# Decay sums of a Mamba-2 mixer: spread over the partitions by DMA instead of by TensorE

## The chip, the cores and the metric

One NeuronCore of a Trainium2 chip runs the whole layer in one launch. The metric is the time of one execution in microseconds (us) on the device. The kernel before takes 945.65 us, the median of three executions (943.99 to 947.36).

## The reference, cut to what matters

The reference is one layer of a decoder: a combined projection, a Mamba-2 mixer (32 heads, chunks of 128 positions), sparse attention, cross attention and a mixture of experts. 256 tokens, width 1024, everything in float32. The change touches only the decays of the mixer:

```
dt   = softplus(dt_raw + dt_bias);  a = -exp(a_log)
a_cs = cumsum(dt * a) over the 128 positions of a chunk         # per head
seg  = a_cs[t] - a_cs[s];  lmat = exp(seg) where s <= t, else 0
y_diag = (C[t].B[s] * lmat[t,s]) @ (x * dt)
```

For every head the kernel needs `a_cs[t]` of all 256 positions t, as a row, on each of the 128 partitions (the positions s), so that it can subtract `a_cs[s]`, which is one number per partition.

## The kernel before, in words

Five instruction streams are written by hand: SP issues the weight DMAs, PE (TensorE) multiplies, ACT (ScalarE) and DVE (VectorE) evacuate, split and compute, POOL (GpSimd) does elementwise products in SBUF. They meet only in counted semaphores, and the order on each engine is the order in the code. There is no planner.

Weights come in units of 1 MB (`units`, 128 partitions x 2048 numbers) through a ring of five raw buffers (`RING`): SP may issue unit n once PE has finished with unit n-5 (`wait_used`, L453 to L463; the loop at L525). Float32 products are made exact enough by splitting each operand in a high and a low part of type fp32r: ACT copies the unit to `hi_w` (L756), DVE subtracts it from the raw unit to `lo_w` (L1110), and PE makes three products for each k (L1684 to L1686). A step `fm_step` is 24 such products for 128 output columns.

The order of the big stages is: convolved columns and queries, the z columns (which run beside the attention softmax), the g columns (16 steps `g0` to `g15`, the gates), then `ao` and `so` (output projections of attention and mixer), the cross attention, and from about 500 us on the experts, whose weights stream in through places that earlier buffers have left.

The mixer's scan runs inside the g stage. For each pair of heads b = 0..15:

- `cumsum_rows(b)` (PE, L1897): two products that spread the running sums of heads 2b and 2b+1 over all partitions, into PSUM bank 4 or 5. The left operand is one column of `head_sel` (a matrix that picks a head's high and low row), broadcast; the right one is `acs_rows`, whose first 32 rows are the high parts of the running sums and whose rows 32 to 63 are the low parts (ACT L907, DVE L1250).
- `exponents(b)` (DVE, L1338): per head three `tensor_scalar` instructions of 128x128, add a bias per partition and take the minimum with 0 (L1348 to L1350). They read the row in PSUM and write `seg`, which lies in the region `work` of SBUF.
- `decays(b)` (ACT, L954): exp, in place.
- POOL L730: `mdec = seg * cbm`, one instruction per head of 128x384, both operands in SBUF.
- `state_sums(b)` (PE, L1869 and L1870): the weighted sums, into bank 6 or 7.
- `y_out(b)` (DVE, L1328), then `gate_y(b)` (POOL, L718, 128x256, both operands in SBUF), `square_y` and `gated_hi` (ACT) and `gated_lo` (DVE, L1335).

Everything is doubled: `exponents(b)` waits until POOL has read the decays of pair b-2, POOL waits for the weighted sums of pair b-2 before it writes `mdec`, and PE waits for `y_out(b-2)` before it reuses the bank. On PE the order within step b is `cumsum_rows(b+1)`, `fm_step(g_b)`, `state_sums(b-1)`; on DVE it is `exponents(b+1)`, `y_out(b-2)`, for even b the split of a unit (L1110), `gated_lo(b-5)`; on POOL it is the two products of pair b and then `gate_y(b-2)`. SP issues in this stage only one unit of weights per two steps (L543).

Of the kernel before, what the change touches and what calls it, by code (L numbers as in the profile page):

```python
# [24 lines left out]
F32 = mybir.dt.float32  # L25
# [37 lines left out]
def hybrid_block(nc, x, mem, norm_mix, w_in, conv_w, conv_b, dt_bias, a_log, d_skip, ssm_norm,  # L63
# [3 lines left out]
    with ctx:  # L67
        def sb(name, shape, dt=F32):
            return ctx.enter_context(nc.sbuf_tensor(name, shape, dt))
# [18 lines left out]
        def place(name, shape, region, dt=F32, skip=0):  # L88
# [28 lines left out]
        qiT = place("qiT", [P, 4, SEQ], "misc")  # L117
        k2 = place("k2", [P, SEQ], "misc", skip=4 * KB)
        ki2 = place("ki2", [P, SEQ], "misc", skip=5 * KB)
        acs_rows = place("acs_rows", [P, SEQ], "misc", F32R, skip=6 * KB)  # L120
        vwdT = place("vwdT", [P, SEQ], "misc", skip=7 * KB)
        dA_four = place("dA_four", [P, NT, 4, SSM_HEADS], "misc", skip=7 * KB)
        isc, selm, dist, caus = (place(n, [P, 384], "misc", skip=8 * KB + 1536 * i)
# [55 lines left out]
        cwrow = flat_cb[0:24, 0:512]  # L179
        prow = flat_cb[0:48, 768:896]  # L180
        sel2 = sb("sel2", [2, P])
        head_sel = sb("head_sel", [P, SSM_HEADS], F32R)
        drow = sb("drow", [2, 16])
        n_it = sb("n_it", [P, 3], I32)
        pos_all = place("pos_all", [P, NT, MAX_PASSES * EXPERTS + TURN], "misc", skip=18 * KB)
# [24 lines left out]
        xo_used = sem("xo_used")  # L210
        hi_done = sem("hi_done")
        lo_done = sem("lo_done")
        x_in = sem("x_in")
        x_tile = [sem(f"x_tile{i}") for i in range(NT)]
        gmix_in = sem("gmix_in")
        ident_ready = sem("ident_ready")
        tr_gain = sem("tr_gain")
        tr_hi = sem("tr_hi")
        mem_in = sem("mem_in")
        prm_in = sem("prm_in")  # L220
        gainf_in = sem("gainf_in")
        consts = sem("consts")
        pool_chain = sem("pool_chain")
        act_chain = sem("act_chain")
# [25 lines left out]
        pn_odd = sem("pn_odd")  # L250
        pt_ready, pt_evac, pv_ready, pv_evac = (sem(n) for n in ("pt_ready", "pt_evac", "pv_ready", "pv_evac"))
        zsilu, gsig = sem("zsilu"), sem("gsig")
        r_ready, seg_ready, dec_ready, m_ready, y_ready, y_used = (
            sem(n) for n in ("r_ready", "seg_ready", "dec_ready", "m_ready", "y_ready", "y_used"))
        yg_ready, sq_ready, ssq_mm, ssq_rows = (sem(n) for n in ("yg_ready", "sq_ready", "ssq_mm", "ssq_rows"))
        y_hi_done, y_lo_done = sem("y_hi_done"), sem("y_lo_done")
        pv_lo, mix_ready, mix_hi, mix_lo, xo_lo = (
# [215 lines left out]
        def _(sp):  # L473
# [37 lines left out]

            for i in range(NT):
                sp.dma_start(xres[:, i, :], x[0, P * i:P * i + P, :]).then_inc(x_tile[i], 16)
            sp.dma_start(g_mix, norm_mix[0, :].rearrange("(p t) -> p t", t=KT)).then_inc(gmix_in, 16)
            def over_raw(slot):

                wait_used(sp, max(n for n in range(len(units)) if slots_of(n)[0] == slot))
# [2 lines left out]
            def over_hi(slot):  # L520

                wait_used(sp, max(n for n in range(len(units)) if slots_of(n)[1] == slot))
                first_load(*OVER_HI[slot])

            for n, (name, src, k) in enumerate(units):  # L525
                if n == XO + 4:
                    for slot in range(XO + 2, XO + RING):
                        over_raw(slot % RING)
                    over_hi((XO + 2) % HI_RING)
                    sp.wait_ge(xs_ready, NT * X_HEADS)  # L530
                    first_load(*OVER_QX)
                if n == RING:
                    sp.wait_ge(evac_act, 1)
                    sp.dma_start(k2[HEAD:P, :], k2[0:HEAD, :]).then_inc(k_copied, 16)
                    sp.dma_start(ki2[0:HEAD, :], ki2[HEAD:P, :]).then_inc(k_copied, 16)
                if n >= RING:
                    wait_used(sp, before_of(n, RING))
                dst = raw_at(raw_w, n).rearrange("p (t n) -> p t n", t=k)
                if n < len(PIECES):
                    for d0, s0, w in PIECES[n]:  # L540
                        sp.dma_start(dst[:, :, d0:d0 + w], cols(w_in, s0, w)).then_inc(landed[n], 16)
                else:
                    sp.dma_start(dst, src).then_inc(landed_sem(n), 16)  # L543
                if n == 2:
                    for dst, src in small_dmas:
                        sp.dma_start(dst, src).then_inc(prm_in, 16)
                if name == "ao3":
                    sp.wait_ge(y_ready, 16)
                    for i in range(NT):
                        sp.dma_start(memx[:, i, :], mem[0, P * i:P * i + P, :]).then_inc(mem_in, 16)  # L550
                if name == "so4":

                    sp.wait_ge(proj_ready, STEP["g15"] + 1)
                    for i in range(NT):
                        sp.dma_start(xres[:, i, :], x[0, P * i:P * i + P, :]).then_inc(x_in, 16)
                if name == "mo00":
                    first_load(0)
                    first_load(1)
                    sp.wait_ge(tr_ready, 8)
                    first_load(2)  # L560
                    first_load(3)
                if name == "vx00":
                    sp.wait_ge(mix_ready, 8)
                    first_load(4)
                    first_load(5)
                if name == "xo00":
                    sp.wait_ge(tr_ready, 12)
                    first_load(8)
                    first_load(9)
# [169 lines left out]
        def _(act):  # L739
# [301 lines left out]
            for i in range(NT):  # L1041
# [7 lines left out]
            nc.scalar.activation(rt[:, 256:320], rt[:, 256:320], ACT.Exp).then_inc(rexp_done, 1)  # L1049
            act.wait_ge(rl_ready, NT)  # L1050
            act.dma_start(gain_f, norm_final.rearrange("(o d) -> o d", o=1).to_broadcast([P, D]))\
                .then_inc(gainf_in, 16)


            def silu_and_y_hi(used, left, root_next=False, first=False):
# [37 lines left out]
        def _(dve):  # L1093
# [72 lines left out]
            for i in range(NT):  # L1166
                dve.wait_ge(rstd_done, i + 1)
                ts_(xn0[:, i, :], xres[:, i, :], st[:, 2 + i:3 + i], None, ALU.mult).then_inc(xn_ready, 1)
            dve.wait_ge(gmix_in, 16)
            columns_of(0, g_mix, u_hi, u_lo, NT)  # L1170
            split_lo_through(2)
            dve.wait_ge(consts, 1)
            tt(head_sel[0:64, :], ident[0:64, 0:32], ident[0:64, 32:64], ALU.add)
            tt(head_sel[64:128, :], ident[64:128, 0:32], ident[64:128, 0:32], ALU.add)
            split_lo_through(UN["qi1"])
            dve.wait_ge(prm_in, 16 * N_PRM)
            dve.wait_ge(prm_tr, 1)
# [63 lines left out]
            def decay_biases():  # L1241

                dve.wait_ge(acs_ready, 1)
                ts_(bias3[:, 0, :], bank[6][:, 0:32], -1.0, None, ALU.mult)
                ts_(bias3[:, 2, :], bank[6][:, 32:64], -1.0, None, ALU.mult)
                nc.vector.tensor_copy(bias3[:, 1, :], bank[6][:, 64:96]).then_inc(acs_done, 1)
                dve.wait_ge(acs_done, 1)
                tt(bias3[:, 1, :], bias3[:, 1, :], bias3[:, 0, :], ALU.add).then_inc(acs_done, 1)
                dve.wait_ge(acs_hi, 1)
                tt(acs_rows[32:64, :], bank[6][32:64, 128:384], acs_rows[32:64, :].bitcast(F32), ALU.subtract)\  # L1250
                    .then_inc(acs_done, 1)


            dve.wait_ge(prm_ready, 3)
# [81 lines left out]
                    .then_inc(y_lo_done, 1)  # L1336

            def exponents(b):  # L1338
                dve.wait_ge(r_ready, b + 1)
                if b == 0:  # L1340
                    dve.wait_ge(pt_ready, 16)
                if b >= 2:
                    dve.wait_ge(m_ready, 2 * (b - 1))
                for a in range(2):
                    h = 2 * b + a
                    sg = seg[:, 2 * (b % 2) + a, :]
                    rr = bank[4 + b % 2][:, 256 * a:256 * a + 256]
                    ts_(sg[:, 0:128], rr[:, 0:128], bias3[:, 0, h:h + 1], 0.0, ALU.add, ALU.min)  # L1348
                    ts_(sg[:, 128:256], rr[:, 128:256], bias3[:, 1, h:h + 1], 0.0, ALU.add, ALU.min)
                    ts_(sg[:, 256:384], rr[:, 128:256], bias3[:, 2, h:h + 1], 0.0, ALU.add, ALU.min)\  # L1350
                        .then_inc(seg_ready, 1)
# [90 lines left out]

            for j in range(4):
                split_lo_through(UN[f"kx{j}"] + 2)
            dve.wait_ge(x_in, 32)
            residual_and_norm("mo", 2, xn1)
            split_lo_through(UN["vx11"])
            columns_of(0, g_x, a_hi, a_lo, NT)
# [205 lines left out]
                    four_experts(n, o, n - 1, 12 * j + LOOPED + 6 * o, n + 1)  # L1654


            dve.wait_ge(gainf_in, 16)
            for i in range(NT):
                dve.wait_ge(f_ssq, i + 1)
                tt(outb[:, i, 0:512], acc_bank[i][0][:, :], gain_f[:, 0:512], ALU.mult).then_inc(f_gained, 1)  # L1660
# [12 lines left out]
        def _(pe):  # L1673
# [144 lines left out]
            def x_turned(j, i):  # L1818

                pe.wait_ge(conv_silu, 8 + 4 * (j + 1))  # L1820
                if (j, i) == (3, 1):
                    pe.wait_ge(acs_done, 3)
                elif 2 * j + i:
                    pe.wait_ge(xt_evac, 2 * j + i)
                for c in range(4):
                    last = tp(xt_bank(j, i)[:, P * c:P * c + P], ysT[:, 4 * j + c, P * i:P * i + P], ident[:, :])
                last.then_inc(xt_ready, 1)
# [44 lines left out]
            def values(b):  # L1872
# [1 line left out]
                if b >= 2:  # L1874
                    pe.wait_ge(pv_lo, b - 1)
                if b == 0:
                    pe.wait_ge(acs_done, 3)
                    pe.wait_ge(xt_evac, 8)
                for a in range(2):
                    last = weighted_sum(bank[6 + b % 2][64 * a:64 * a + 64, :], small_tm[:, 0, 0:HEAD],  # L1880
# [12 lines left out]
                    scores(b + 2)  # L1893
                prob_transposes(b)


            def cumsum_rows(b):  # L1897

                if b < 2:
                    pe.wait_ge(sc_used, 16)  # L1900
                else:
                    pe.wait_ge(seg_ready, 2 * (b - 1))
                for a in range(2):
                    left = head_sel[:, 2 * b + a:2 * b + a + 1].to_broadcast([P, P])
                    last = mm(bank[4 + b % 2][:, 256 * a:256 * a + 256], left, acs_rows[:, :], start=True, stop=True)
                last.then_inc(r_ready, 1)

            def sum_squares(j):

# [16 lines left out]
                                        xdt[:, 1, HEAD * h:HEAD * h + HEAD], mdec[:, 2 * ((b + 1) % 2) + a, :])  # L1926
                last.then_inc(y_ready, 1)

            cumsum_rows(0)
            pe.wait_ge(xdt_done, 8)  # L1930
            for b in range(16):
                if b + 1 < 16:
                    cumsum_rows(b + 1)
                if b % 2 == 0:
                    w = use_unit(f"g{b // 2}")
                fm_step(f"g{b}", w, P * (b % 2), u_parts)
# [329 lines left out]
```

## Time and profile before

| | |
|---|---|
| median of 3 executions | 945.65 us (943.99 to 947.36) |
| profiled execution, its own time | 943.7 us |
| its span | 941.9 us |
| PE busy | 769.1 us (82%) |
| DVE busy | 403.4 us (43%) |
| ACT busy | 302.5 us (32%) |
| POOL busy | 140.8 us (15%) |
| HBM read | 275.54 MB, 294 GB/s over the span |

Busy times are sums over the whole span; each stage has a limit of its own, so the shares are to be read stage by stage. Matmuls overlap (each lasts about 0.28 us and the next starts 0.12 us after it), so what counts on PE is the distance between the starts. The time of an execution is 1.8 us more than the span of the profile.

### The profile page before, as it was taken

What the parts mean: (1) busy time and instruction counts of PE and PEld (TensorE: products, weight loads), DVE (VectorE), ACT (ScalarE), POOL (GpSimd) and SP (SyncE); (2) the same over time, 40 slices, a digit from 0 to 9 for tenths busy, and PEclk for the clock granted to TensorE, in tenths of its full rate; (3) what the DMA queues carried; (4) which work ended last, traced back from release to release, by engine and by line L of the source; (5) the groups of instructions that cost most, each with busy time, mean ns of one, the idle gap of its engine ahead of it and who ended that gap; (6) DMA issues with size and microseconds to landing.
All of it is one profiled execution on the core that took longest, in us unless ns stands there. A gap on an engine that the chain in (4) does not pass through costs nothing.

```text
span 941.9 us, 13196 instructions
## 1 busy us (share of the span) xinstructions
PE 769.1 (82%) x5431; PEld 549.0 (58%) x5431; DVE 403.4 (43%) x755; ACT 302.5 (32%) x495; POOL 140.8 (15%) x131
## 2 busy tenths in 40 slices
PE   5999999999999999999999785566764666575564
PEld 5899998898889999888774341121321212231121
DVE  5899986767987764483553211000110001010002
ACT  5655666658776434454350000000000000100002
POOL 1001359837970000000000000000000000000000
PEclk9999999999999999999999978776788777798778
DMA  8655454443347669757389999999999999999995
GB/s 217 206 176 180 140 174 135 135 133 114 118 155 199 200 195 366 268 194 270 117 315 392 421 422 420 422 422 421 421 421 421 422 421 422 421 421 422 421 422 228
DMA packets 110518, 277.58 MB, mean 295 GB/s; under 512 B 13106, under 2 KB 76770, under 8 KB 86906
## 3 DMA queue, kind: packets, MB, share of 16 engines
q1 hardware_dynamic: 110170, 275.95, 77.8%
q8 instruction: 43, 0.70, 0.3%
q10 hardware_dynamic: 288, 0.79, 0.2%
q14 instruction: 17, 0.14, 0.0%
HBM read 275.54 MB, written 1.05 MB: 294 GB/s over the span
## 4 chain that ended last, share of the span: by engine, by line
PE 46%; DMA 33%; SPq 7%; DVE 6%; ACT 4%; issue 2%; POOL 2%; DVEq 0%; ACTq 0%
DMA moe<-in_w_e_gate_dram 11%; PE bank L1684 10%; PE bank L1686 10%; PE bank L1685 10%; DMA moe<-in_w_e_up_dram 8%; DMA moe<-in_w_e_down_dram 8%; PE bank L2132 6%; SPq L489 5%; DMA moe_last<-in_w_e_up_dram 2%; DVE lo_w L1110 2%; PE bank L2164 2%; ACT hi_w L756 1%; PE bank L1869 1%; DMA moe_last<-in_w_e_down_dram 1%; DMA raw_w<-in_w_in_dram 1%
## 5 line engine op out<-in xcount | busy, mean ns | idle before, releaser
L2132 PE MATMUL bank<-moe,xg 128*32 128x512 f32 x952 | 163.8, 798 | 94.6 <-DMA moe<-in_w_e_up_dram 54.2
L1110 DVE TENSOR_TENSOR lo_w<-raw_w,hi_w 128x2048 fp32r<-128x2048 f32 (+1 forms) x72 | 157.8, 2197 | 67.7 <-ACT hi_w L756 67.4
L1684 PE MATMUL bank<-u_hi,hi_w 128*128 128x256 f32 x616 | 177.2, 288 | 1.3 <-DVE work L1286 1.2
L1686 PE MATMUL bank<-u_hi,lo_w 128*128 128x256 f32 x616 | 174.0, 282 | 0.0
L2132 PEld LDWEIGHTS bank<-moe,xg 128*32 128x32 f32 x952 | 43.2, 141 | 196.2 <-issue 195.9
L1685 PE MATMUL bank<-u_lo,hi_w 128*128 128x256 f32 x552 | 156.0, 283 | 0.0
L756 ACT ACTIVATE hi_w<-raw_w 128x2048 fp32r<-128x2048 f32 (+1 forms) x72 | 128.4, 1786 | 36.1 <-PE bank L1686 23.9
L1684 PEld LDWEIGHTS bank<-u_hi,hi_w 128*128 128x128 f32 x616 | 117.8, 191 | 4.8 <-issue 4.5
L1686 PEld LDWEIGHTS bank<-u_hi,lo_w 128*128 128x128 f32 x616 | 117.8, 191 | 0.0
L1685 PEld LDWEIGHTS bank<-u_lo,hi_w 128*128 128x128 f32 x552 | 105.6, 191 | 0.0
L2164 PE MATMUL bank<-moe,moe_buf 128*32 128x512 f32 x488 | 71.1, 705 | 37.5 <-DMA moe<-in_w_e_down_dram 29.8
L1065 ACT ACTIVATE y_pair_hi<-bank 128x512 fp32r<-128x512 f32 x16 | 9.6, 597 | 276.9 <-PE bank L2164 276.9
L2164 PEld LDWEIGHTS bank<-moe,moe_buf 128*32 128x32 f32 x488 | 19.0, 126 | 82.8 <-issue 73.3
L1625 DVE SCALAR_TENSOR_TENSOR moe_buf<-moe_buf,st,bank 128x512 f32<-128x512 f32 x8 | 6.0, 747 | 134.6 <-PE bank L2132 128.3
L1638 DVE TENSOR_TENSOR y_pair_lo<-bank,y_pair_hi 128x512 fp32r<-128x512 f32 x16 | 11.1, 692 | 108.1 <-ACT y_pair_hi L1065 108.1
L1612 DVE CAST ST<-bank 128x256 fp32r<-128x256 f32 x8 | 3.4, 423 | 114.2 <-PE bank L2144 114.2
L1057 ACT ACTIVATE moe_buf<-bank 128x512 f32<-128x512 f32 x8 | 4.8, 597 | 143.7 <-PE bank L2132 143.7
L2132 PE MATMUL bank<-moe_last,xg 128*32 128x512 f32 x56 | 39.0, 864 | 10.9 <-DMA moe<-in_w_e_gate_dram 10.9
L730 POOL TENSOR_TENSOR work<-work,cbm 128x384 f32<-128x384 f32 x32 | 37.9, 1205 | 13.0 <-ACT work L954 12.3
L1684 PE MATMUL bank<-a_hi,hi_w 128*128 128x256 f32 x128 | 36.7, 286 | 1.7 <-issue 1.1
L1684 PE MATMUL bank<-y_hi,hi_w 128*128 128x256 f32 x128 | 36.4, 284 | 0.0
L1685 PE MATMUL bank<-y_lo,hi_w 128*128 128x256 f32 x128 | 36.2, 283 | 0.0
(323 smaller groups left out, 1325.7 us busy)
## 6 DMA issues: line engine op xcount, KB each, us to landing
moe<-in_w_e_gate_dram SPq DMA_DIRECT2D x60, 1024.0 KB, 26.4
moe<-in_w_e_up_dram SPq DMA_DIRECT2D x58, 1024.0 KB, 26.6
moe<-in_w_e_down_dram SPq DMA_DIRECT2D x55, 1024.0 KB, 26.7
raw_w<-in_w_in_dram SPq DMA_DIRECT2D x34, 1024.0 KB, 5.6
raw_w<-in_w_ssm_out_dram SPq DMA_DIRECT2D x8, 1024.0 KB, 5.6
raw_w<-in_w_xkv_dram SPq DMA_DIRECT2D x8, 1024.0 KB, 6.0
moe<-in_w_e_down_dram SPq DMA_DIRECT2D x9, 512.0 KB, 7.4
raw_w<-in_w_att_out_dram SPq DMA_DIRECT2D x4, 1024.0 KB, 5.3
```

What stands on the lines that cost most here:

```text
L489: sp.dma_start(dst, src).then_inc(moe_landed[s] if early is None else early, 16)
L730: nc.gpsimd.tensor_tensor(mdec[:, 2 * ((b + 1) % 2) + a, :], seg[:, 2 * (b % 2) + a, :], cbm[:, h // 8, :], ALU.mult).then_inc(m_ready, 1)
L756: nc.scalar.activation(hi_at(m), raw_at(raw_w, m), ACT.Copy).then_inc(hi_done, 1)
L1065: nc.scalar.activation(y_pair_hi[:, c, :], bank[2 + c][:, :], ACT.Copy).then_inc(m_yhi, 1)
L1110: tt(raw_at(lo_w, m), raw_at(raw_w, m), hi_at(m).bitcast(F32), ALU.subtract).then_inc(lo_done, 1)
L1638: tt(y_pair_lo[:, c, :], bank[2 + c][:, :], y_pair_hi[:, c, :].bitcast(F32), ALU.subtract).then_inc(m_ylo, 1)
L1684: mm(dst, left[0], right[0], start=first, stop=False)
L1685: mm(dst, left[0], right[1], start=False, stop=False)
L1686: return mm(dst, left[1], right[0], start=False, stop=last)
L1869: mm(dst[:, 0:256], left0, right[:, 0:256], start=True, stop=False, skip_group_check=True)
L2132: last = mm(ps[CAP * a:CAP * a + CAP, :], xg[:, k, P * o + CAP * a:P * o + CAP * a + CAP], w[:, k % (KT // 2), :], start=(k == 0), stop=(k ...
L2164: last = mm(bank[2 + c][CAP * a:CAP * a + CAP, :], hT[:, k, CAP * a:CAP * a + CAP], w[:, k % 2, 512 * c:512 * c + 512], start=(k == 0), st ...
```

## The change

The two products per pair of heads are gone from PE, and with them `head_sel` and the low rows of `acs_rows`, which is now plain float32. Instead SP writes the 32 running-sum rows (32 x 256) once to a scratch in memory, and for every pair of heads reads two rows back, each broadcast to all 128 partitions (128 KB each, 32 such DMAs). They land in four pairs of 1 KB buffers in SBUF, which lie over buffers of the attention that are dead by then. The three DVE instructions per head read the row there instead of in PSUM. SP does this for pairs 0 to 3 ahead of unit `g3` and for two pairs ahead of each of the units `g5`, `g6`, `g7`, `ao0`, `ao1` and `ao2`. Some semaphores that had one use each are merged with others to stay within their number (`x_in`, `gmix_in`, `gainf_in`), with no change of what waits for what. What the prediction speaks of:

```diff
-        acs_rows = place("acs_rows", [P, SEQ], "misc", F32R, skip=6 * KB)
+        acs_rows = place("acs_rows", [P, SEQ], "misc", skip=6 * KB)
+        sums_dram = nc.dram_tensor("sums_dram", (SSM_HEADS, SEQ), F32).ap()
+        running = [[place(f"running{n}{a}", [P, SEQ], "misc", skip=kb) for a, kb in enumerate(two)]
+                   for n, two in enumerate(((8192, 12800), (4096, 5120), (9728, 10752), (11776, 7168)))]
...
+            def running_sums(b):
+
+                if b == 0:
+                    sp.wait_ge(acs_hi, 1)
+                    sp.dma_start(sums_dram[:, :], acs_rows[0:SSM_HEADS, :]).then_inc(sums_out, 16)
+                if b < 4:
+                    sp.wait_ge(sums_out, 16)
+                    sp.wait_ge(mask_ready, 1)
+                    sp.wait_ge(idx_ready, 4)
+                    sp.wait_ge(albi_ready, 16)
+                else:
+                    sp.wait_ge(seg_ready, 2 * (b - 4) + 2)
+                for a in range(2):
+                    sp.dma_start(running[b % 4][a][:, :], sums_dram[2 * b + a:2 * b + a + 1, :].to_broadcast([P, SEQ]))\
+                        .then_inc(rows_in[b % 4], 16)
...
                 if n >= RING:
                     wait_used(sp, before_of(n, RING))
+                if n == UN["z6"] + RING:
+                    for b in range(4):
+                        running_sums(b)
+                if UN["g0"] + RING <= n < UN["g6"] + RING:
+                    for b in range(2):
+                        running_sums(2 * (n - UN["g0"] - RING) + 4 + b)
...
-            tt(head_sel[0:64, :], ident[0:64, 0:32], ident[0:64, 32:64], ALU.add)
-            tt(head_sel[64:128, :], ident[64:128, 0:32], ident[64:128, 0:32], ALU.add)
...
-                dve.wait_ge(acs_hi, 1)
-                tt(acs_rows[32:64, :], bank[6][32:64, 128:384], acs_rows[32:64, :].bitcast(F32), ALU.subtract)\
-                    .then_inc(acs_done, 1)
...
             def exponents(b):
-                dve.wait_ge(r_ready, b + 1)
+                dve.wait_ge(rows_in[b % 4], 32 * (b // 4 + 1))
...
-                    rr = bank[4 + b % 2][:, 256 * a:256 * a + 256]
+                    rr = running[b % 4][a]
...
-            def cumsum_rows(b):
-
-                if b < 2:
-                    pe.wait_ge(sc_used, 16)
-                else:
-                    pe.wait_ge(seg_ready, 2 * (b - 1))
-                for a in range(2):
-                    left = head_sel[:, 2 * b + a:2 * b + a + 1].to_broadcast([P, P])
-                    last = mm(bank[4 + b % 2][:, 256 * a:256 * a + 256], left, acs_rows[:, :], start=True, stop=True)
-                last.then_inc(r_ready, 1)
...
-            cumsum_rows(0)
             pe.wait_ge(xdt_done, 8)
             for b in range(16):
-                if b + 1 < 16:
-                    cumsum_rows(b + 1)
```

## Rows read from the trace of the kernel before

**Rows 1.** The page's 40 slices of 23.5 us: busy tenths of TensorE and GpSimd.
```profile
PE   5999999999999999999999785566764666575564
POOL 1001359837970000000000000000000000000000
```

**Rows 2.** Stretches: us, busy us (instructions) per engine, granted clock, DMA share, GB/s.
```profile
208.00:276.00 68.00, 67.68 (x574) 59.37 (x574) 60.15 (x133) 50.32 (x86) 59.15 (x47) 1.00 0.39 125
...
447.00:465.00 18.00, 15.30 (x76) 12.78 (x77) 11.10 (x28) 6.64 (x16) 0.00 (x0) 1.00 0.29 104
```

**Rows 3.** Chain that ended last, 205 to 275 us and the experts: start, us, what.
```profile
208.69 0.26 DVE work L1348
...
210.70 1.90 ACT hi_w L756
...
528.74 23.15 DMA moe_last<-in_w_e_up_dram
```

**Rows 4.** TensorE in order of time, 265.8 to 276 us: start us, us, line.
```profile
266.56 0.40 PE L1870 MATMUL bank<-work,xdt 128*64 128x128 f32 x4
266.88 0.51 PE L1905 MATMUL bank<-acs_rows,head_sel 128*128 128x256 f32 x2
...
267.35 0.28 PE L1685 MATMUL bank<-u_lo,hi_w 128*128 128x256 f32 x1
...
270.66 0.40 PE L1870 MATMUL bank<-work,xdt 128*64 128x128 f32 x4
...
271.21 0.28 PE L1685 MATMUL bank<-u_lo,hi_w 128*128 128x256 f32 x1
```

**Rows 5.** GpSimd in order of time, 207 to 275 us.
```profile
228.64 2.00 POOL L730 TENSOR_TENSOR work<-work,cbm 128x384 f32<-128x384 f32 x2
...
261.86 2.80 POOL L718 TENSOR_TENSOR ysT<-ysT,zs 128x256 f32<-128x256 f32 x1
264.62 2.16 POOL L730 TENSOR_TENSOR work<-work,cbm 128x384 f32<-128x384 f32 x2
266.96 0.92 POOL L718 TENSOR_TENSOR ysT<-ysT,zs 128x256 f32<-128x256 f32 x1 [0.18 <-DVE ysT L1328]
267.83 2.01 POOL L730 TENSOR_TENSOR work<-work,cbm 128x384 f32<-128x384 f32 x2
269.79 0.74 POOL L718 TENSOR_TENSOR ysT<-ysT,zs 128x256 f32<-128x256 f32 x1
```

**Rows 6.** VectorE in order of time, the same stretch.
```profile
261.66 2.40 DVE L1110 TENSOR_TENSOR lo_w<-raw_w,hi_w 128x2048 fp32r<-128x2048 f32 x1 [0.38 <-ACT hi_w L756]
263.98 0.96 DVE L1335 SCALAR_TENSOR_TENSOR y_lo<-ysT,prm,y_hi 128x256 fp32r<-128x256 f32 x1
264.86 0.34 DVE L1348 TENSOR_SCALAR work<-bank,bias 128x128 f32<-128x128 f32 x1
265.12 0.34 DVE L1349 TENSOR_SCALAR work<-bank,bias 128x128 f32<-128x128 f32 x1
```

**Rows 7.** Single lines: duration ns min/median/max, first and last start us, forms.
```profile
L1225 DVE TENSOR_SCALAR isc<-work,small_tm x2: 279/316/353, 36.9 to 37.2; 128x128 f32<-128x128 f32 x1, 128x256 f32<-128x256 f32 x1
...
L1227 DVE SCALAR_TENSOR_TENSOR isc<-work,small_tm,isc x14: 341/418/486, 37.6 to 45.8; 128x128 f32<-128x128 f32 x7, 128x256 f32<-128x256 f32 x7
...
L1335 DVE SCALAR_TENSOR_TENSOR y_lo<-ysT,prm,y_hi x16: 468/482/1234, 234.6 to 289.0; 128x256 fp32r<-128x256 f32 x16
```

**Rows 8.** SP's queue in order of time.
```profile
199.94 7.93 SPq L543 DMA_DIRECT2D raw_w<-in_w_in_dram  x2
...
257.40 0.37 SPq L543 DMA_DIRECT2D raw_w<-in_w_att_out_dram  x1
```

**Rows 9.** DMA issues: an issue's ns, and KB with us to landing.
```profile
L546 SPq DMA_DIRECT2D prm<-in_b_re_dram x1: 441/441/441, 14.3 to 14.3; - x1
...
out_dram<-outb SPq DMA_DIRECT2D x3, 256.0 KB, 2.3
work<-in_norm_final_dram ACTq DMA_DIRECT2D x1, 512.0 KB, 6.8
```

More of the change, by code:

```diff
@@ L181, in hybrid_block @@
         sel2 = sb("sel2", [2, P])
-        head_sel = sb("head_sel", [P, SSM_HEADS], F32R)
         drow = sb("drow", [2, 16])
@@ L212, in hybrid_block @@
         lo_done = sem("lo_done")
-        x_in = sem("x_in")
         x_tile = [sem(f"x_tile{i}") for i in range(NT)]
-        gmix_in = sem("gmix_in")
+        gain_in = sem("gain_in")
         ident_ready = sem("ident_ready")
@@ L220, in hybrid_block @@
         prm_in = sem("prm_in")
-        gainf_in = sem("gainf_in")
         consts = sem("consts")
@@ L252, in hybrid_block @@
         zsilu, gsig = sem("zsilu"), sem("gsig")
-        r_ready, seg_ready, dec_ready, m_ready, y_ready, y_used = (
-            sem(n) for n in ("r_ready", "seg_ready", "dec_ready", "m_ready", "y_ready", "y_used"))
+        sums_out = sem("sums_out")
+        rows_in = [sem(f"rows_in{n}") for n in range(4)]
+        seg_ready, dec_ready, m_ready, y_ready, y_used = (
+            sem(n) for n in ("seg_ready", "dec_ready", "m_ready", "y_ready", "y_used"))
         yg_ready, sq_ready, ssq_mm, ssq_rows = (sem(n) for n in ("yg_ready", "sq_ready", "ssq_mm", "ssq_rows"))
@@ L513, in _ @@
                 sp.dma_start(xres[:, i, :], x[0, P * i:P * i + P, :]).then_inc(x_tile[i], 16)
-            sp.dma_start(g_mix, norm_mix[0, :].rearrange("(p t) -> p t", t=KT)).then_inc(gmix_in, 16)
+            sp.dma_start(g_mix, norm_mix[0, :].rearrange("(p t) -> p t", t=KT)).then_inc(gain_in, 16)
             def over_raw(slot):
@@ L554, in _ @@
                     for i in range(NT):
-                        sp.dma_start(xres[:, i, :], x[0, P * i:P * i + P, :]).then_inc(x_in, 16)
+                        sp.dma_start(xres[:, i, :], x[0, P * i:P * i + P, :]).then_inc(x_tile[i], 16)
                 if name == "mo00":
@@ L1051, in _ @@
             act.dma_start(gain_f, norm_final.rearrange("(o d) -> o d", o=1).to_broadcast([P, D]))\
-                .then_inc(gainf_in, 16)
+                .then_inc(gain_in, 16)
             def silu_and_y_hi(used, left, root_next=False, first=False):
@@ L1168, in _ @@
                 ts_(xn0[:, i, :], xres[:, i, :], st[:, 2 + i:3 + i], None, ALU.mult).then_inc(xn_ready, 1)
-            dve.wait_ge(gmix_in, 16)
+            dve.wait_ge(gain_in, 16)
             columns_of(0, g_mix, u_hi, u_lo, NT)
@@ L1444, in _ @@
                 split_lo_through(UN[f"kx{j}"] + 2)
-            dve.wait_ge(x_in, 32)
+            for i in range(NT):
+                dve.wait_ge(x_tile[i], 32)
             residual_and_norm("mo", 2, xn1)
@@ L1654, in _ @@
                     four_experts(n, o, n - 1, 12 * j + LOOPED + 6 * o, n + 1)
-            dve.wait_ge(gainf_in, 16)
+            dve.wait_ge(gain_in, 32)
             for i in range(NT):
@@ L1821, in x_turned @@
                 if (j, i) == (3, 1):
-                    pe.wait_ge(acs_done, 3)
+                    pe.wait_ge(acs_done, 2)
+                    pe.wait_ge(acs_hi, 1)
                 elif 2 * j + i:
@@ L1876, in values @@
                 if b == 0:
-                    pe.wait_ge(acs_done, 3)
+                    pe.wait_ge(acs_done, 2)
+                    pe.wait_ge(acs_hi, 1)
                     pe.wait_ge(xt_evac, 8)
```

## The prediction

> **What bounds the kernel now.** I read the page's slices first: TensorE is busy nine tenths or more up to slice 21, then falls to six or seven, and GpSimd is nearly full in just one stretch, slices 9 to 11, which is where the change lies [rows 1]. The whole chain comes next. It shows that the experts wait for their weights from 528 us on [rows 3]; these weights go into places that the earlier stages free one after the other, so a delay or a gain in an early stage moves all of the tail with it. I count a us of the g stage as a us of the whole. The g stage itself, 208 to 276 us, has TensorE busy 67.68 of 68 us, GpSimd 59.15 and VectorE 60.15 [rows 2]. TensorE is the bound, but the reader should see how close the next one is. In order of time GpSimd starts the pair of products L730 at 228.64 and the same pair ten steps on at 267.83 [rows 5], 3.92 us a step, and nearly no idle time is noted between its instructions. TensorE's step is 4.10 us (L1870 at 266.56 and at 270.66) [rows 4], plus a sum of squares now and then. So GpSimd has under 0.2 us a step to spare.
>
> Why is GpSimd so full? Its own work is 2 x 1.0 us (L730) and 0.74 us (L718 undisturbed) [rows 5], 2.74 us a step. The rest is waiting inside instructions. The L718 that starts at 261.86 lasts 2.80 us; over the same time VectorE runs L1110, whose two inputs lie in SBUF, from 261.66 to 264.06 [rows 5, 6]. Then the roles turn: L1335, again two SBUF inputs, issued at 263.98, lasts 0.96 instead of 0.47 us [rows 6, 7], because L718 ends only at 264.66. One runs, the other stands still. But the exponents that follow at 264.86, whose row lies in PSUM, start 0.26 us apart and last 0.34 us beside a running L730 [rows 5, 6]: they disturb nothing and are not disturbed.
>
> **What goes, on TensorE.** Two products a step. From the first L1870 to the second product of the next step it is 267.35 - 266.56 = 0.79 us with them and 271.21 - 270.66 = 0.55 without [rows 4]. So 0.24 us a step, 16 x 0.24 = 3.8 us in all, if TensorE stays the bound. The step would be 3.86 us, under GpSimd's 3.92: even with GpSimd undisturbed, little of the 3.8 us could be kept.
>
> **What changes, on VectorE.** 96 instructions of 128x128 now have input and output in SBUF. The only such `tensor_scalar` with this size is L1225: 279 ns at 128 columns and 353 at 256, 0.58 ns a column; L1227, with two SBUF inputs, needs 341 and 486, 1.13 ns a column [rows 7]. So a one-input instruction within SBUF runs at double rate. Each exponent gets 0.06 us shorter (0.34 to 0.28), its distance 0.20 instead of 0.26: VectorE saves 0.36 us a step, which bounds nothing. But double rate needs twice the paths to SBUF that the PSUM form uses, and the second path is what L1110 and L718 fight for. I take it that the new exponents exclude GpSimd as L1110 does. No row shows the two at once, so this is bounded from both sides: at nothing (they coexist, the rival below), and at full exclusion.
>
> The Trainium skill (SBUF — State Buffer, section Who interferes with whom) says that VectorE in a two-port mode and GpSimd block each other for the whole instruction, and that a `tensor_scalar` within SBUF can enter that mode. By that rule the sum below holds, and the rival of peaceful coexistence falls; the rows show the exclusion for two-input instructions only.
>
> Now the sum, per two steps. GpSimd: 4 x 1.0 + 2 x 0.74 = 5.5 us. VectorE's instructions that exclude: L1110 2.2 us, L1335 2 x 0.39, together 3.0. New: 12 exponents x 0.20 = 2.4. If nothing overlaps the period is 10.9 us, 5.45 a step. At the other end an exponent holds the path only while its data flow, 128 x 0.58 ns = 0.07 us; then 12 x 0.07 = 0.9 us is added to today's 7.9: 8.8, or 4.4 a step. I take 5.0, nearer to the upper end: L1335 shows that a short VectorE instruction waits for a whole one of GpSimd, and then GpSimd takes its turn between two exponents, so that VectorE's six stand in line with up to three instructions of GpSimd of 0.74 to 1.0 us each. Today these overlap. What is left to overlap is `y_out` (PSUM input) and the wait for ACT. From the pair at 228.64 to the end of the stage there are 11 steps: 11 x (5.0 - 3.92) = +12 us. Ends: 11 x 0.48 = +5 and 11 x 1.53 = +17. Before 228 us GpSimd has pauses, and I count nothing. TensorE's removed products are worth nothing then: TensorE waits for L730 in each step. After the stage the `ao` steps read nothing of the mixer, so nothing more is lost there.
>
> A stop-and-go TensorE could be granted less than full clock. In the stretch 447 to 465 us it is busy 15.30 of 18 us at a granted 1.00 [rows 2], and here it would be busy about 3.86 of 5.0: I count nothing.
>
> **What is added, on SP and DMA.** Ahead of unit `g3`, today issued at 199.94 [rows 8], SP now writes the scratch, waits for it (2.3 us, as the stores of 256 KB [rows 9]), and issues eight broadcasts of 128 KB at 0.44 us each (L546, a broadcast too [rows 9]). The other waits (mask, index, the ALiBi tiles) were met before. Rows for pair 0 are issued by 203.2 and land, at most 6.8 us later (the 512 KB broadcast [rows 9]) and at least 2.3, at 205.5 to 210. Today `exponents(0)` reads at 208.69, and it is on the chain: ACT's L756 follows at 210.70 [rows 3]. So 0 to 1.3 us late, and pair 1 no more; I take +0.7. Behind the waiting SP stands only unit `g3`, late by 6 us, to be issued at about 206; its first product is six steps away, over 20 us. Later pairs: two ahead of a unit every two steps, four DMAs of 0.44 us before the unit, whose first use is ten steps away. The last two rows are issued from 257.40 on and needed at 264.86 [rows 6, 8], 7.5 us later, against at most 6.8 to land plus up to 0.9 for the second; the wait for `seg_ready` of the pair four before is always met by then, as that pair lies six steps back. No loss. 4 MB more traffic in a stretch with a DMA share of 0.39 [rows 2] is free.
>
> **Small change ahead.** DVE L1250, in the conv stage, and two tiny instructions at the start go: at most 0.4 us; I take -0.4.
>
> **Sum.** 943.7 (the profiled execution) + 12 + 0.7 - 0.4 = 956.0. That execution lies 1.95 us under the median of 945.65, so in terms of the median 958 us. The terms' ends give +4.6 to +18.3 us: 950 to 964 is this case's own range.
>
> **Rivals.**
>
> *Coexistence.* The one-input exponents do not exclude GpSimd; only their own time falls. For it: no row with both. Against: the double rate. GpSimd then keeps 3.92 us a step, the late end of TensorE follows it, and 1 to 2 us are won at the tail, less 0.7 for the late first rows: 944.5 us, no change that can be told.
>
> *TensorE's gain is kept.* It decides if GpSimd is not the second bound after all, for instance if it drops its lag by shorter waits on L1110. Place: each step of the g stage; price: 16 x 0.24 = 3.8 us, or with the 0.51 us that the pair L1905 lasts on the page at most 8. Then it is 941 us (3.8, with 0.7 and 0.4 cancelling nearly). Against it: GpSimd's 3.92 us a step, fully laid end to end.
>
> *Late rows.* 128 partitions read the same 1 KB of memory. If a pair takes longer than 7.5 us to land, each further us delays two steps together: with 10 us, eight times 2.5, +20 us on the rest, 975 us. Against it: the 512 KB broadcast in 6.8 us [rows 9].
>
> **Chances.** Forecast (exclusion) 0.72, late rows 0.06, coexistence 0.13, TensorE's gain kept 0.09. A difference under 0.3% (2.8 us) can't be told from none. Slower than that: 0.72 + 0.06 = 0.78. Within: most of coexistence and a little of the last, 0.14. Faster: 0.08. The range 944 to 966 holds the forecast's bounds, with a little above them, and coexistence.
>
> **What would show it.** In the after profile: 96 exponents of about 0.28 us where GpSimd is idle and up to 1.3 us where it is not; L730 pairs longer than 2.0 us; GpSimd's pair-to-pair distance of about 5 us; TensorE idle before L1869 waiting for POOL L730; exponents that wait for a DMA at most in pair 0. If L730 and the exponents overlap at 2.0 and 0.28 us, the exclusion is wrong and so is the sum. If the step is under 4.2 us, the forecast has failed.

## The result, and the profile after

The changed kernel takes 957.06 us (median of 4 executions, 955.34 to 962.09), the kernel before 946.5 us beside it (4 executions). The ratio is 1.0121 with a 95% interval of 1.0100 to 1.0142: 1.2% slower, clear of noise. The forecast was 958 us. The profiled execution took 956.54 us, with a span of 954.8 us; before it was 943.7 and 941.9. The medians lie 10.6 us apart and the profiled spans 12.9, because the profiled execution of the kernel before (943.7) is faster than its four others.

The slices of the page, TensorE and GpSimd again, answer to [rows 1]; below them two stretches, with columns as in [rows 2].

```profile
PE   5999999998889999999899857756676556575565
POOL 1002359837772000000000000000000000000000
```

```profile
208.00:276.00 68.00, 59.54 (x485) 52.54 (x484) 64.66 (x114) 43.62 (x72) 49.51 (x38) 0.97 0.61 181
276.00:290.00 14.00, 9.57 (x73) 7.91 (x72) 13.13 (x21) 10.42 (x16) 11.52 (x10) 0.88 0.13 30
```

TensorE was busy 67.68 of 68 us in this stretch; now it is 59.54, and the stage goes on until 289 us. VectorE is busier (64.66 against 60.15) although each of its exponents does less, and GpSimd is less busy (49.51 against 59.15): it waits instead. The end of the stage is best read in SP's queue, where the loads of `mem` wait for the last weighted sums. They start at 276.35 in the kernel before and 12.4 us later in this one; the span grew by 12.9 us. So practically all of it is here. Within the stage, from 231 to 270 us, VectorE is busy 39.00 of 39 us in this kernel, where it was 37.24.

SP's queue at the head of the stage and the DMAs' times to landing (columns as in [rows 8, 9]):

```profile
199.87 0.34 SPq L531 DMA_DIRECT2D sums_dram<-acs_rows  x1
201.37 3.69 SPq L540 DMA_DIRECT2D running<-sums_dram  x8
205.10 2.70 SPq L567 DMA_DIRECT2D raw_w<-in_w_in_dram  x2
...
288.75 0.82 SPq L574 DMA_DIRECT2D xdt<-in_mem_dram  x2
```

```profile
running<-sums_dram SPq DMA_DIRECT2D x32, 128.0 KB, 3.2
...
sums_dram<-acs_rows SPq DMA_DIRECT2D x1, 32.0 KB, 1.5
```

GpSimd in order of time, as in [rows 5]; L754 is what L730 was, L742 what L718 was.

```profile
229.50 2.01 POOL L754 TENSOR_TENSOR work<-work,cbm 128x384 f32<-128x384 f32 x2
...
244.75 2.15 POOL L754 TENSOR_TENSOR work<-work,cbm 128x384 f32<-128x384 f32 x2
248.24 0.91 POOL L742 TENSOR_TENSOR ysT<-ysT,zs 128x256 f32<-128x256 f32 x1 [1.33 <-DVE ysT L1347]
249.11 2.00 POOL L754 TENSOR_TENSOR work<-work,cbm 128x384 f32<-128x384 f32 x2
252.25 2.72 POOL L742 TENSOR_TENSOR ysT<-ysT,zs 128x256 f32<-128x256 f32 x1 [1.14 <-DVE ysT L1347]
...
279.64 1.99 POOL L754 TENSOR_TENSOR work<-work,cbm 128x384 f32<-128x384 f32 x2
```

The same pair ten steps on: 279.64 - 229.50 = 50.14 us, 5.01 us a step, where it was 3.92. And this is VectorE over one and a half of these steps (L1367 to L1369 are the exponents, L1347 is `y_out`, L1134 the split, L1354 `gated_lo`); it answers to [rows 6].

```profile
244.99 1.03 DVE L1367 TENSOR_SCALAR work<-running,bias 128x128 f32<-128x128 f32 x1
245.94 1.04 DVE L1368 TENSOR_SCALAR work<-running,bias 128x128 f32<-128x128 f32 x1
246.91 0.28 DVE L1369 TENSOR_SCALAR work<-running,bias 128x128 f32<-128x128 f32 x1
247.11 0.27 DVE L1367 TENSOR_SCALAR work<-running,bias 128x128 f32<-128x128 f32 x1
...
247.69 0.47 DVE L1347 SCALAR_TENSOR_TENSOR ysT<-ysT,prm,bank 128x256 f32<-128x256 f32 x1
248.08 0.47 DVE L1354 SCALAR_TENSOR_TENSOR y_lo<-ysT,prm,y_hi 128x256 fp32r<-128x256 f32 x1
248.48 0.75 DVE L1367 TENSOR_SCALAR work<-running,bias 128x128 f32<-128x128 f32 x1
249.15 1.05 DVE L1368 TENSOR_SCALAR work<-running,bias 128x128 f32<-128x128 f32 x1
250.13 1.06 DVE L1369 TENSOR_SCALAR work<-running,bias 128x128 f32<-128x128 f32 x1
251.11 0.28 DVE L1367 TENSOR_SCALAR work<-running,bias 128x128 f32<-128x128 f32 x1
```

Read the two fences against each other. The exponent issued at 248.48 lasts 0.75 us because L742 (248.24 to 249.15) is running. The next, at 249.15, lasts 1.05: it stands behind the first of the two L754 that start at 249.11; the one at 250.13 stands behind the second. After that GpSimd has nothing to do, since its next work is the product with the `y_out` that comes after the exponents on VectorE, and the remaining three pass in 0.28 us each. Two of the six exponents wait in the one step and three in the next, by (1.03 + 1.04 + 0.75 + 1.05 + 1.06) - 5 x 0.28 = 3.5 us per two steps. The list of waits (who <- for whom, us in total, times, longest) from 208 to 290 us names the consequences:

```profile
POOL ysT L742 <- DVE ysT L1347: 14.3, 12, 1.3
...
PE bank L1890 <- DVE ysT L1347: 10.1, 6, 2.2
...
PE bank L1890 <- POOL work L754: 2.5, 2, 2.2
```

GpSimd and TensorE both wait for `y_out`, which stands behind the exponents on VectorE. TensorE waits for GpSimd's products only twice.

### The profile page after: what moved, and what is told of

Same layout as the page of the kernel before. It is cut to its first block, busy times and chain, and to the rows that moved or that the text cites. A ratio compares the mean times of both kernels' runs of the same rounds, so it can differ in the third digit from the quotient of the medians.

```text
span 954.8 us, 13178 instructions
## 1 busy us (share of the span) xinstructions
PE 768.4 (80%) x5399; PEld 548.6 (57%) x5399; DVE 418.9 (44%) x752; ACT 303.5 (32%) x495; POOL 143.5 (15%) x131
## 4 chain that ended last, share of the span: by engine, by line
PE 44%; DMA 30%; SPq 7%; POOL 6%; issue 5%; DVE 5%; ACT 2%; POOLq 0%; DVEq 0%; ACTq 0%
DMA moe<-in_w_e_up_dram 11%; PE bank L1704 10%; PE bank L1706 9%; PE bank L1705 9%; DMA moe<-in_w_e_gate_dram 9%; PE bank L2140 6%; DMA moe<-in_w_e_down_dram 6%; SPq L491 6%; POOL work L754 4%; PE bank L2172 3%; DMA moe_last<-in_w_e_up_dram 3%; DVE lo_w L1134 2%; PE bank L2123 2%; DMA moe_last<-in_w_e_down_dram 1%; DMA raw_w<-in_w_in_dram 1%
## 5 line engine op out<-in xcount | busy, mean ns | idle before, releaser
L1134 DVE TENSOR_TENSOR lo_w<-raw_w,hi_w 128x2048 fp32r<-128x2048 f32 (+1 forms) x72 | 156.3, 2175 | 65.1 <-ACT hi_w L780 64.7
L1704 PE MATMUL bank<-u_hi,hi_w 128*128 128x256 f32 x616 | 180.2, 293 | 0.8 <-DVE work L1305 0.8
L754 POOL TENSOR_TENSOR work<-work,cbm 128x384 f32<-128x384 f32 x32 | 36.8, 1171 | 11.8 <-ACT work L978 11.8
```

Source lines behind the costliest of these rows:

```text
L754: nc.gpsimd.tensor_tensor(mdec[:, 2 * ((b + 1) % 2) + a, :], seg[:, 2 * (b % 2) + a, :], cbm[:, h // 8, :], ALU.mult).then_inc(m_ready, 1)
L1134: tt(raw_at(lo_w, m), raw_at(raw_w, m), hi_at(m).bitcast(F32), ALU.subtract).then_inc(lo_done, 1)
L1704: mm(dst, left[0], right[0], start=first, stop=False)
```

## The experiments

Times are medians; ratios are to the kernel before, run beside on the same chip. "Stage end" is the start of the loads of `mem` in the profiled execution, 276.35 us before and 288.75 after. "Step" is GpSimd's pair-to-pair distance over ten steps. Both come from one execution each, so a difference of a few tenths of a us in them is not sure; the profiled execution of e7 took 949.53 us, over its median.

| run | time, us | ratio, 95% | stage end | step |
|---|---|---|---|---|
| the change | 957.06 | 1.0121 (1.0100 to 1.0142) | 288.75 | 5.01 |
| e1, SBUF source alone | (1437.66) | | 288.55 | 5.04 |
| e2, one of three | (1425.73) | | 277.25 | 4.07 |
| e3, two pairs of products | (1424.43) | | 275.46 | 3.91 |
| e4, one path | 944.5 | 0.9987 (0.9969 to 1.0006) | 275.73 | 3.92 |
| e5, DMAs beside | 946.17 | 0.9998 (0.9978 to 1.0018) | 276.22 | 3.92 |
| e6, PSUM output | 943.8 | 0.9984 (0.9965 to 1.0003) | 275.67 | 3.90 |
| e7, one path and gate | 946.44 | 1.0003 (0.9987 to 1.0019) | 277.41 | 4.15 |
| e8, before and gate | 947.23 | 1.0007 (0.9992 to 1.0023) | 276.93 | 4.14 |
| e9, place only | 958.82 | 1.0147 (1.0127 to 1.0167) | 288.75 | 5.03 |
| e10, ACT's block | 944.04 | 0.9985 (0.9970 to 0.9999) | 275.23 | 3.83 |
| e11, ACT's block and gate | 943.32 | 0.9981 (0.9966 to 0.9996) | 274.46 | 3.87 |

The times of e1 to e3 can't be compared with the others. With other decays the router sends the tokens elsewhere; the three execute about 17,800 instructions instead of 13,196, 480 us more, all of it behind the mixer, where the loop over further passes of the experts stands. I had not foreseen this in what I expected of them, and the times named there can't be tested. I read their g stage in the trace; their times can be compared with each other (e1 - e3 = 13.2 us, e2 - e3 = 1.3 us).

**e1: only the place that VectorE reads.**

```diff
-                    rr = bank[4 + b % 2][:, 256 * a:256 * a + 256]
-                    ts_(sg[:, 0:128], rr[:, 0:128], bias3[:, 0, h:h + 1], 0.0, ALU.add, ALU.min)
+                    ts_(sg[:, 0:128], tri[:, :], bias3[:, 0, h:h + 1], 0.0, ALU.add, ALU.min)
...
```

> The kernel before with one edit: the exponents read a constant 128x128 tile in SBUF instead of the PSUM rows. TensorE still makes all 32 products, no DMA is added. Left out: the running sums are made but not used. Theory (one-input exponents within SBUF exclude GpSimd): the whole loss is here without the change's DMAs, +10 to +12 us, about 957; exponents of 0.28 us with some of 1.0 us, GpSimd's pairs 5.0 us a step apart. Rival (the loss comes from the DMAs or from TensorE's lost work): 944 to 947.

The stage ends at 288.55, as in the changed kernel, with every one of TensorE's products in place and no DMA added. The rows have the same pattern at the same times, GpSimd above and VectorE below:

```profile
248.91 2.00 POOL L730 TENSOR_TENSOR work<-work,cbm 128x384 f32<-128x384 f32 x2
252.04 2.73 POOL L718 TENSOR_TENSOR ysT<-ysT,zs 128x256 f32<-128x256 f32 x1 [1.14 <-DVE ysT L1328]
```

```profile
248.28 0.75 DVE L1347 TENSOR_SCALAR work<-tri,bias 128x128 f32<-128x128 f32 x1
248.95 1.06 DVE L1348 TENSOR_SCALAR work<-tri,bias 128x128 f32<-128x128 f32 x1
249.94 1.05 DVE L1349 TENSOR_SCALAR work<-tri,bias 128x128 f32<-128x128 f32 x1
250.91 0.27 DVE L1347 TENSOR_SCALAR work<-tri,bias 128x128 f32<-128x128 f32 x1
```

So the whole delay of the stage comes with the place of one operand.

**e5 and e9: the DMAs, without and with the place.** Both have the 33 DMAs, VectorE's wait for them, and TensorE's 32 products. e5 reads PSUM, e9 SBUF:

```diff
-                    rr = bank[4 + b % 2][:, 256 * a:256 * a + 256]
+                    rr = running[b % 4][a]
```

> The changed kernel with TensorE's 32 products back and the exponents reading them in PSUM; the 33 DMAs are issued as in the change and VectorE waits for each pair of rows before it goes on. Nothing left out. Theory: the rows come in time and cost nothing, 946 to 947. Rival (late rows, or SP's queue held up): 950 or more, with exponents that wait for a DMA.

> The kernel with both, the DMAs and TensorE's 32 products (as in the run with the DMAs beside), but the exponents read their rows in SBUF; the products are made and not used. Nothing left out of the result. Against that run only the place that VectorE reads is changed. Theory: the whole loss, 957, with GpSimd's pairs 5.0 us a step apart; TensorE's products cost nothing there. Rival (part of the loss is TensorE's stop and go or the products' absence): another time than the changed kernel's 957 by over 2 us.

e5 is the kernel before in time (0.9998) and in stage end. SP's DMAs, 4 MB of traffic and the first rows cost nothing that can be measured. e9 is the changed kernel again (958.82 against 957.06, the intervals overlap, the same stage end of 288.75), and 12.6 us above e5, from which that one line parts it. One thing in it is not as its expectation says: `acs_rows` was kept in fp32r for the products, so the rows it spreads are the high parts of the sums only. The program runs to its end without further passes (13,245 instructions, as in e5), so its time can be read. With the exclusion there, TensorE's 32 products make no difference that can be told.

**e4 and e6: one end of the exponent outside SBUF.**

```diff
-                    ts_(sg[:, 0:128], rr[:, 0:128], bias3[:, 0, h:h + 1], 0.0, ALU.add, ALU.min)
...
+                    zero = bank[4][:, 0:128]
+                    stt(sg[:, 0:128], rr[:, 0:128], bias3[:, 0, h:h + 1], zero, ALU.add, ALU.min)
...
```

> The changed kernel with one edit: each exponent is a scalar_tensor_tensor whose minimum is taken with a tile of zeros in PSUM, so that it still reads its row from SBUF (delivered by the DMAs) but has just one SBUF input and can't run at double rate. Nothing left out. Theory (double rate is what excludes GpSimd): no exponent waits, each lasts about 0.34 us, the loss is gone: 944 to 946. Rival (any reading of SBUF by VectorE meets GpSimd): stays at 957.

```diff
-                    sg = seg[:, 2 * (b % 2) + a, :]
...
+                    sg = bank[3 + h % 3]
...
-                    nc.scalar.activation(sg, sg, ACT.Exp).then_inc(dec_ready, 1)
+                    nc.scalar.activation(seg[:, h % 4, :], bank[3 + h % 3][:, 0:384], ACT.Exp).then_inc(dec_ready, 1)
```

> The changed kernel with the exponents written to PSUM (three banks in turn) and ACT's exp reading them there and writing the same SBUF tile as before. One end of the exponent is outside SBUF, so no double rate. Nothing left out. Theory: no exclusion, GpSimd again the bound at 3.9 us a step: 944 to 946. Rival (it is the input's place alone that counts): 957.

Both take the loss away, and both read the very rows in SBUF that the DMAs deliver. In e4 one input is in SBUF, one in PSUM, and the output in SBUF; in e6 (second fence) the input is in SBUF and the output in PSUM. Beside them runs a pair of GpSimd's, 248.69 to 250.87 in e4:

```profile
248.93 0.34 DVE L1370 SCALAR_TENSOR_TENSOR work<-running,bias,bank 128x128 f32<-128x128 f32 x1
249.19 0.34 DVE L1371 SCALAR_TENSOR_TENSOR work<-running,bias,bank 128x128 f32<-128x128 f32 x1
249.45 0.33 DVE L1372 SCALAR_TENSOR_TENSOR work<-running,bias,bank 128x128 f32<-128x128 f32 x1
```

```profile
248.99 0.34 DVE L1370 TENSOR_SCALAR bank<-running,bias 128x128 f32<-128x128 f32 x1
249.24 0.34 DVE L1371 TENSOR_SCALAR bank<-running,bias 128x128 f32<-128x128 f32 x1
```

They last 0.34 us like the exponents from PSUM [rows 6], not 0.28, and none waits: the longest of the 96 lasts 0.35 us in either run. So it is neither the read of SBUF nor the write to SBUF alone; the form that takes 0.28 us, with its one input and its output both there, is the one that shuts GpSimd out and is shut out by it. The Trainium skill (SBUF — State Buffer, section Who interferes with whom) says this of VectorE's two-port modes, and that an instruction with at most one SBUF input outside them does not contend; these runs agree on both counts, with 1.03 to 1.06 us against 0.34 us beside the same GpSimd instruction.

**e3: TensorE's relief alone.**

```diff
-                if b + 1 < 16:
+                if b + 1 < 2:
                     cumsum_rows(b + 1)
...
```

> The kernel before with TensorE's products for pairs 0 and 1 only; all later pairs read those rows in PSUM again, no DMA. Left out: the running sums of pairs 2 to 15. It measures what the removed TensorE work is worth alone. Theory (GpSimd at 3.92 us a step is the next bound): -1 to -2 us, 945. Rival (TensorE's time is the whole bound): 14 x 0.24 = -3.4 us or more, 943.

The stage ends 0.9 us earlier, of 14 x 0.24 = 3.4 us that TensorE no longer works; GpSimd's step stays at 3.91 us. As forecast, the next bound takes most of it, but the trace shows where. From 231 to 270 us TensorE is busy 39.00 of 39 us here too, with sums 3.86 to 3.87 us apart (4.43 where a sum of squares lies between them), and gets 2 us ahead. Then its last weighted sums wait 1.68 us for L730:

```profile
271.41 0.66 PE L1869 MATMUL bank<-work,xdt 128*64 128x256 f32 x4
...
274.54 0.66 PE L1869 MATMUL bank<-work,xdt 128*64 128x256 f32 x4 [1.68 <-POOL work L730]
```

**e2: fewer exclusive instructions.**

```diff
-                    ts_(sg[:, 256:384], rr[:, 128:256], bias3[:, 2, h:h + 1], 0.0, ALU.add, ALU.min)\
+                    ts_(sg[:, 256:384], tri[:, :], bias3[:, 2, h:h + 1], 0.0, ALU.add, ALU.min)\
```

> The kernel before, but of the three exponents per head only the third reads the constant SBUF tile (two exclusive instructions a step instead of six); the two others read PSUM. Left out: the row of the third. If the price is the time that the exclusive instructions last, a third of the loss: +3 to +4 us, 950. If the price is the waiting in line for whole GpSimd instructions, one wait for each exclusive instruction that meets a busy GpSimd, two waits a step instead of three: +7 to +9 us, 954.

Both numbers were wrong: the stage ends just 0.9 us later than in the kernel before (e2 - e3 in time: 1.3 us). VectorE, beside a pair L730 that starts at 240.79:

```profile
241.03 0.34 DVE L1348 TENSOR_SCALAR work<-bank,bias 128x128 f32<-128x128 f32 x1
241.29 0.34 DVE L1349 TENSOR_SCALAR work<-bank,bias 128x128 f32<-128x128 f32 x1
241.55 0.50 DVE L1350 TENSOR_SCALAR work<-tri,bias 128x128 f32<-128x128 f32 x1
```

By the time that the exclusive one is issued, two others have run beside the first L730, and it waits only for what is left of it, 0.2 us. The 32 of the stage last 0.51 us in the median. As I read these rows, the price follows neither from the instructions' length nor from their number, but from how much of GpSimd's time VectorE has nothing else to run beside; no run varies that alone.

**e7, e8, e10 and e11: can the removed products be made to pay?** e7 adds to e4, and e8 to the kernel before, this move for even b; POOL's `gate_y` then serves odd b only:

```diff
+                if b % 2 == 0:
...
+                    dve.wait_ge(y_used, b + 1)
+                    tt(ysT[:, b, :], ysT[:, b, :], zs[:, b, :], ALU.mult).then_inc(yg_even, 1)
```

> The variant whose exponents have one SBUF input and a PSUM tile of zeros, and in addition the product with silu(z) of every even block moved from GpSimd to VectorE (0.74 us less on GpSimd per two steps, 0.39 more on VectorE). Nothing left out. Theory (after the exclusion is gone GpSimd is the bound, and relieved of this it falls under TensorE's 3.86 us a step): the 3.8 us of the removed products show, 941 to 943. Rival (the exponents' stage is bound elsewhere): as without the move, 944 to 946.

> The kernel before with only the move of the even blocks' product with silu(z) from GpSimd to VectorE. Nothing left out. Theory (there TensorE is the bound at 4.10 us a step): no change, 946 to 947, at best a part of the lag at the stage's end. Rival (GpSimd is already the bound): -3 us or more.

No gain, where 941 to 943 us was expected of e7; in e7 and e8 the step grows to 4.15 and 4.14 us and the stage ends 1.1 and 0.6 us later than before. From 231 to 270 us VectorE is busy 38.86 of 39 us in both, GpSimd only 32.3 and 32.2: the bound has moved to VectorE. The moved product has two SBUF inputs and lasts 0.85 us on VectorE in the median of e8, not the 0.39 us that e7's expectation counts. So VectorE has to be relieved first: in the block with t in the second chunk and s in the first no minimum is needed, and ACT can take it from the row by itself (the fence is against e4).

```diff
-                    stt(sg[:, 128:256], rr[:, 128:256], bias3[:, 1, h:h + 1], zero, ALU.add, ALU.min)
...
-                    nc.scalar.activation(sg, sg, ACT.Exp).then_inc(dec_ready, 1)
+                    two = sg.rearrange("p (n t) -> p n t", t=P)[:, 0::2, :]
+                    nc.scalar.activation(two, two, ACT.Exp)
+                    nc.scalar.activation(sg[:, P:2 * P], running[b % 4][h % 2][:, P:2 * P], ACT.Exp,
+                                         bias=bias3[:, 1, h:h + 1]).then_inc(dec_ready, 1)
```

> The variant with one SBUF input and a PSUM tile of zeros, and in addition the block in which t lies in the second chunk and s in the first (always at most 0, so no minimum is needed) is done by ACT straight from the SBUF row, exp with a bias: VectorE makes two exponents per head instead of three. Nothing left out. Theory (GpSimd at 3.93 us a step is the bound and VectorE's waits are inside its slack): 944, as without. Rival (VectorE's line is the bound, as GpSimd's waits for y_out say): 0.5 us a step less on it, 941 to 942.

> The same with ACT doing the one block, and the product with silu(z) of every even block moved from GpSimd to VectorE, which now has room for it. Nothing left out. Theory (both GpSimd and VectorE were full; relieved of 0.37 and of 0.1 us a step they fall under TensorE's 3.86 us): TensorE-bound at last, the stage 3 to 4 us shorter than before the change, 941 to 943. Rival (ACT's added 0.5 us a step or the new waits bind): 944 to 947.

e10 comes to 944.04 us (ratio 0.9985, 0.9970 to 0.9999), little beyond e4 and as expected: with two exponents fewer a step on VectorE, GpSimd is busy 39.00 of 39 us from 231 to 270 us, so in e4 GpSimd, and not VectorE, set the step after TensorE. e11 moves the product as well. TensorE's own step is the same in both e4 and e11. Its weighted sums in e4, then in e11:

```profile
247.85 0.66 PE L1893 MATMUL bank<-work,xdt 128*64 128x256 f32 x4
...
251.72 0.66 PE L1893 MATMUL bank<-work,xdt 128*64 128x256 f32 x4
```

```profile
247.78 0.66 PE L1900 MATMUL bank<-work,xdt 128*64 128x256 f32 x4
...
251.64 0.66 PE L1900 MATMUL bank<-work,xdt 128*64 128x256 f32 x4
```

251.64 - 247.78 = 3.86 us a step, what the prediction worked out for TensorE without the two products, and 251.72 - 247.85 = 3.87 in e4. What changes is TensorE's wait for GpSimd before the last sums: 1.73 us in e4, 0.88 in e10, 0.55 in e11. The stage of e11 ends at 274.46, 1.9 us before that of the kernel before, where 3 to 4 was expected; the time is 943.32 us, ratio 0.9981 (0.9966 to 0.9996), just above the expected 941 to 943. It is the lowest median here and has the change in it, but e4, e6 and e10 can't be told from it (their intervals overlap).

## Why the prediction was right

**The bound before.** Right: TensorE first, GpSimd next (e10). Two things in it were off. The margin of under 0.2 us sets GpSimd's 3.92 against 4.10, a TensorE step without a sum of squares; with it four steps take 3 x 4.10 + 4.68 = 17.0 us, 4.24 a step. And e7 and e8 show that VectorE leaves no room either. I had its 60.15 busy us in front of me [rows 2] and took it for slack, since many of its instructions wait inside.

**What goes on TensorE.** 0.24 us a step was the right size: e3, e4 and e11 make a step of 3.86 or 3.87. That it would be worth nothing next to the exclusion is shown by e9 (products there) against the change (products gone), and that it would be worth little even without it by e3, e4 and e6 (0.6 to 0.9 us earlier at the stage's end). The reason given, a step of 3.86 under GpSimd's 3.92, leaves the sum of squares out again: TensorE does run at its own pace, and loses the gain where the last sums wait for GpSimd (e3).

**The exclusion.** Right as a mechanism and shown by one operand's place (e1, e9 against e5) and by two ways out of it (e4, e6). The exponents' length came out as inferred, 0.28 us, with a distance of 0.20.

**Its price.** 5.0 us a step was forecast and 5.01 measured; +12 us, and 12.4 at the stage's end. The value was a judgement between 4.4 and 5.45, not a sum, so that it came within 0.01 us is luck. Its direction is not: an exponent does wait for a whole GpSimd instruction and then loses the next turn. What I had not said is which engine would end up as the one that sets the pace: it is VectorE, in its order, and GpSimd has pauses of 1.33 and 1.14 us a pair. So two of the listed signs did not come. L754's pairs are not longer than L730's were (2.00 and 2.15 us), since it is the exponents that stand in line. And TensorE, which was to wait for L730 in each step, waits 10.1 us for `y_out` on VectorE and 2.5 us for GpSimd. A price by counted waits or by length alone fails where the exclusive instructions are fewer (e2).

**First rows.** The term of +0.7 us was mis-sized: it is 0. The scratch landed in 1.5 us instead of 2.3, the rows in 3.2 instead of up to 6.8, and the first exponent was issued at 208.53, no later than before. Unit `g3` was issued at 205.10, where I had about 206.

**The clock.** I counted nothing. The granted clock was 0.97 from 208 to 276 us and 0.88 from 276 to 290, when it had been 1.00 before, while TensorE waited a part of each step. In stretches of 3 us it was under 1.00 from 258 to 264 us (0.68, 0.75) and from 279 to 285 (0.59, 0.84), partly at the lower of its two levels of 1.2 and 2.4 GHz; in the 3 us before, TensorE had been busy 1.25 and 0.77 us, but after 0.80 us from 285 to 288 the clock stayed at 1.00. Its sums at 258.48 and 263.83 lie 5.35 us apart, where the same step ten us earlier (248.31 to 252.31) took 4.00. In the first stretch e1, with the same stop and go at 1.00, ends its stage at the same time, so the lower clock cost nothing that can be seen: VectorE sets the pace.

**The small change ahead.** -0.4 us can't be told apart: the first exponent is 0.07 us earlier.

**Rivals.** Coexistence is refuted by the rows of the changed kernel; the kept gain by e3; late rows by e5. Two of their prices were added up wrong: 945.65 - 3.8 + 0.7 - 0.4 is 942 us, not 941, and 20 us on the rest of 958 is 978, not 975. The forecast does not use them.

## What to carry to other kernels

Before a product on TensorE is replaced by a broadcast into SBUF, look at what VectorE does with the result: reading it from PSUM may be what lets VectorE and GpSimd run side by side. Where both engines are close to full, count the instructions of VectorE that have all their tensors in SBUF and run at double rate or with two inputs there, and ask what else VectorE can run beside each GpSimd instruction. Here a single PSUM operand, even a tile of zeros or an output that the next engine reads anyway, cost 0.06 us an instruction of 128x128 (0.34 for 0.28) and gave the overlap back.

## What the runs showed of the hardware that was not expected

A 32 KB store to memory and the 128 KB broadcasts of one 1 KB row to 128 partitions landed 1.5 us and 3.2 us (2.7 to 4.9) after they were issued, in a stage with a DMA share of 0.6. In the changed kernel TensorE was busy 59.54 of 68 us at a granted clock of 0.97, then 9.57 of 14 us at 0.88; in e1 it was busy 61.13 us over the first of these stretches at 1.00.
